# ConvFFN in an eight-core encoder kernel: 256-token tiles, with the down projection accumulated chunk by chunk

## The edit

Both ConvFFN phases call a new function. Its tiles are of 256 tokens, 16 per phase. The halves of four PSUM banks hold all eight down-projection accumulators through a tile; the two up projections of a chunk share one of three further banks, and the last bank serves the norms. The down matmuls of a chunk are issued two chunks later. The last tap's scaling and bias move from ScalarE to GpSimd. Work buffers of a chunk rotate over four. The load and norm of the next tile are issued before the chunks of the present one, with two `xt` buffers. `rmsnorm` and `final_out` take a bank and a width.

```diff
+    def phase_ffn2(self, layer, final=False):
...
+        TF = 256
+        NTF = T // TF
...
+        xt = [ar.alloc([128, 8, TF], F32, f"fxt{k}") for k in range(2)]
+        xn = [ar.alloc([128, 8, TF], BF16, f"fxn{k}") for k in range(2)]
+        sq = ar.alloc([128, 8, TF], BF16, "fsq")
...
+        NR = 4
+        hb = [[ar.alloc([128, TF + 2], F32, f"hb{k}_{br}") for br in range(2)] for k in range(NR)]
+        yb = [[ar.alloc([128, TF], F32, f"yb{k}_{br}") for br in range(2)] for k in range(NR)]
+        actb = [ar.alloc([128, TF], BF16, f"actb{k}") for k in range(NR)]
...
+        accb = self.ps[0:4]
+        ub = self.ps[4:7]
+        nb = self.ps[7]
+        xv = self.XT.ap.rearrange("(c p) t -> p c t", p=128)
+
+        def load_norm(t):
+            x_ = xt[t % 2]
+            S.dma("sync", lambda e: e.dma_start(out=x_.ap, in_=xv[:, :, t * TF:(t + 1) * TF]), reads=[self.XT.b], writes=[x_.b])
+            self.rmsnorm(x_, xn[t % 2], sq, rs[t % 2], 6 + layer, p=nb)
+
+        def down(t, j):
+            a_ = actb[j % NR]
+            for jo in range(8):
+                bank = accb[jo // 2]
+                cs_ = (jo % 2) * TF
+                st = (j == 0 and jo % 2 == 0)
+                S.op("tensor", lambda e, bank=bank, cs_=cs_, jo=jo, st=st, a_=a_, j=j: e.matmul(out=bank.ap[:, cs_:cs_ + TF], lhsT=w_dn.ap[:, j, jo * 128:(jo + 1) * 128], rhs=a_.ap,
+                                                                                       start=st, stop=(j == NH - 1), skip_group_check=True),
+                     reads=[w_dn.b, a_.b], writes=[bank.b])
+
+        load_norm(0)
+        for t in range(NTF):
+            x_ = xt[t % 2]
+            xn_ = xn[t % 2]
+            if t + 1 < NTF:
+                load_norm(t + 1)
+            for j in range(NH):
+                U = ub[j % 3]
+                k = j % NR
+                for br in range(2):
+                    cidx = br * NH + j
+                    h_ = hb[k][br]
+                    y_ = yb[k][br]
+                    col = br * TF
+                    for kc in range(8):
+                        S.op("tensor", lambda e, kc=kc, U=U, col=col, br=br, j=j, xn_=xn_: e.matmul(out=U.ap[:, col:col + TF], lhsT=w_up.ap[:, kc, br * DFF + j * 128:br * DFF + (j + 1) * 128],
+                                                                                  rhs=xn_.ap[:, kc, :], start=(kc == 0), stop=(kc == 7)),
+                             reads=[w_up.b, xn_.b], writes=[U.b])
+                    S.op("scalar", lambda e, h_=h_, U=U, col=col: e.copy(out=h_.ap[:, 2:TF + 2], in_=U.ap[:, col:col + TF]), reads=[U.b], writes=[h_.b])
+                    S.op("gpsimd", lambda e, h_=h_, cidx=cidx: e.tensor_copy(out=h_.ap[:, 0:2], in_=halo.ap[:, cidx, :]), reads=[halo.b], writes=[h_.b])
+                    S.op("gpsimd", lambda e, h_=h_, cidx=cidx: e.tensor_copy(out=halo.ap[:, cidx, :], in_=h_.ap[:, TF:TF + 2]), reads=[h_.b], writes=[halo.b])
+                    S.op("gpsimd", lambda e, h_=h_, y_=y_, cidx=cidx: e.tensor_scalar(out=y_.ap, in0=h_.ap[:, 2:TF + 2], scalar1=cw.ap[:, 2, cidx:cidx + 1], scalar2=cb.ap[:, cidx:cidx + 1],
+                                                                                     op0=ALU.mult, op1=ALU.add), reads=[h_.b, cw.b, cb.b], writes=[y_.b])
+                for tap in (1, 0):
+                    for br in range(2):
...
+                        S.op("vector", lambda e, h_=h_, y_=y_, cidx=cidx, tap=tap: e.scalar_tensor_tensor(out=y_.ap, in0=h_.ap[:, tap:tap + TF], scalar=cw.ap[:, tap, cidx:cidx + 1], in1=y_.ap,
+                                                                                                 op0=ALU.mult, op1=ALU.add), reads=[h_.b, cw.b, y_.b], writes=[y_.b])
...
+                S.op("scalar", lambda e, g_=g_: e.activation(out=g_.ap, in_=g_.ap, func=AF.Gelu_apprx_tanh), reads=[g_.b], writes=[g_.b])
+                S.op("gpsimd", lambda e, g_=g_, u_=u_, a_=a_: e.tensor_tensor(out=a_.ap, in0=g_.ap, in1=u_.ap, op=ALU.mult), reads=[g_.b, u_.b], writes=[a_.b])
+                if j >= 2:
+                    down(t, j - 2)
+            down(t, NH - 2)
+            down(t, NH - 1)
+            for jo in range(8):
+                bank = accb[jo // 2]
+                cs_ = (jo % 2) * TF
+                S.op("vector", lambda e, bank=bank, cs_=cs_, jo=jo, x_=x_: e.tensor_tensor(out=x_.ap[:, jo, :], in0=bank.ap[:, cs_:cs_ + TF], in1=x_.ap[:, jo, :], op=ALU.add),
+                     reads=[bank.b, x_.b], writes=[x_.b])
+            if not final:
+                S.dma("sync", lambda e, t=t, x_=x_: e.dma_start(out=xv[:, :, t * TF:(t + 1) * TF], in_=x_.ap), reads=[x_.b], writes=[self.XT.b])
+            else:
+                self.final_out(t, x_, fsq, frs, otm, p=nb, TN=TF)
+        S.barrier()
```

More of the change, by code:

```diff
@@ L337, in evac, with rmsnorm @@
                      reads=reads, writes=writes)
-    def rmsnorm(self, xt, xn, sq, rs, gidx, nfeat=D):
+    def rmsnorm(self, xt, xn, sq, rs, gidx, nfeat=D, p=None):
         S = self.S
         S.op("scalar", lambda e: e.activation(out=sq.ap, in_=xt.ap, func=AF.Square), reads=[xt.b], writes=[sq.b])
-        p = self.psum()
+        if p is None:
+            p = self.psum()
+        N = xt.ap.shape[2]
         for c in range(8):
-            S.op("tensor", lambda e, c=c: e.matmul(out=p.ap, lhsT=self.onesb.ap, rhs=sq.ap[:, c, :], start=(c == 0), stop=(c == 7)),
+            S.op("tensor", lambda e, c=c: e.matmul(out=p.ap[:, 0:N], lhsT=self.onesb.ap, rhs=sq.ap[:, c, :], start=(c == 0), stop=(c == 7)),
                  reads=[self.onesb.b, sq.b], writes=[p.b])
-        S.op("scalar", lambda e: e.activation(out=rs.ap, in_=p.ap, func=AF.Sqrt, bias=self.epsb.ap[:, 0:1], scale=1.0 / nfeat),
+        S.op("scalar", lambda e: e.activation(out=rs.ap, in_=p.ap[:, 0:N], func=AF.Sqrt, bias=self.epsb.ap[:, 0:1], scale=1.0 / nfeat),
              reads=[p.b, self.epsb.b], writes=[rs.b])
@@ L828, in phase_ffn @@
         S.barrier()
-    def final_out(self, i, xt, sq, rs, otm):
+    def phase_ffn2(self, layer, final=False):
+        S = self.S
+        ar = self.ar
+        ar.reset()
+        TF = 256
+        NTF = T // TF
+        w_up = ar.alloc([128, 8, 2 * DFF], BF16, "w_up")
+        w_dn = ar.alloc([128, NH, D], BF16, "w_dn")
+        self.load_w(w_up, self.ffn_w_up[layer])
+        self.load_w(w_dn, self.ffn_w_down[layer])
+        cw = ar.alloc([128, 3, 44], F32, "cw")
+        cb = ar.alloc([128, 44], F32, "cb")
+        S.dma("sync", lambda e: e.dma_start(out=cw.ap, in_=self.ffn_conv_w[layer]), writes=[cw.b])
+        S.dma("sync", lambda e: e.dma_start(out=cb.ap, in_=self.ffn_conv_b[layer]), writes=[cb.b])
+        xt = [ar.alloc([128, 8, TF], F32, f"fxt{k}") for k in range(2)]
+        xn = [ar.alloc([128, 8, TF], BF16, f"fxn{k}") for k in range(2)]
+        sq = ar.alloc([128, 8, TF], BF16, "fsq")
+        rs = [ar.alloc([128, TF], F32, f"frs{k}") for k in range(2)]
+        NR = 4
+        hb = [[ar.alloc([128, TF + 2], F32, f"hb{k}_{br}") for br in range(2)] for k in range(NR)]
+        yb = [[ar.alloc([128, TF], F32, f"yb{k}_{br}") for br in range(2)] for k in range(NR)]
+        actb = [ar.alloc([128, TF], BF16, f"actb{k}") for k in range(NR)]
+        halo = ar.alloc([128, 44, 2], F32, "halo")
+        S.op("gpsimd", lambda e: e.memset(halo.ap, 0.0), writes=[halo.b])
+        if final:
+            otm = [ar.alloc([128, D], F32, f"otm{k}") for k in range(2)]
+            fsq = ar.alloc([128, 8, TF], BF16, "ffsq")
+            frs = ar.alloc([128, TF], F32, "ffrs")
+        accb = self.ps[0:4]
[40 more added lines that the diff above has]
+                    for br in range(2):
+                        cidx = br * NH + j
+                        h_ = hb[k][br]
+                        y_ = yb[k][br]
+                        S.op("vector", lambda e, h_=h_, y_=y_, cidx=cidx, tap=tap: e.scalar_tensor_tensor(out=y_.ap, in0=h_.ap[:, tap:tap + TF], scalar=cw.ap[:, tap, cidx:cidx + 1], in1=y_.ap,
+                                                                                                 op0=ALU.mult, op1=ALU.add), reads=[h_.b, cw.b, y_.b], writes=[y_.b])
+                g_ = yb[k][0]
+                u_ = yb[k][1]
+                a_ = actb[k]
+                S.op("scalar", lambda e, g_=g_: e.activation(out=g_.ap, in_=g_.ap, func=AF.Gelu_apprx_tanh), reads=[g_.b], writes=[g_.b])
[14 more added lines that the diff above has]
+        S.barrier()
@@ L831, in final_out @@
+    def final_out(self, i, xt, sq, rs, otm, p=None, TN=TS):
         S = self.S
         S.op("scalar", lambda e: e.activation(out=sq.ap, in_=xt.ap, func=AF.Square), reads=[xt.b], writes=[sq.b])
-        p = self.psum()
+        p0 = p if p is not None else self.psum()
         for c in range(8):
[L835 to L838, removed]
+            S.op("tensor", lambda e, c=c: e.matmul(out=p0.ap[:, 0:TN], lhsT=self.onesb.ap, rhs=sq.ap[:, c, :], start=(c == 0), stop=(c == 7)),
```

(20 more changed lines are left out.)

## The computation

```python
def causal_depthwise_conv(x, w):
    K = w.shape[0]
    S = x.shape[1]
    xp = jnp.pad(x, ((0, 0), (K - 1, 0), (0, 0)))
    y = xp[:, 0:S, :] * w[0]
    for tap in range(1, K):
        y = y + xp[:, tap:tap + S, :] * w[tap]
    return y

def conv_ffn(xn, w_up, conv_w, conv_b, w_down):
    h = causal_depthwise_conv(xn @ w_up, conv_w) + conv_b
    g, u = jnp.split(h, 2, axis=-1)
    return (jax.nn.gelu(g) * u) @ w_down

# per layer, last step:
        x = x + conv_ffn(rms_norm(x, ffn_norm[layer]), ffn_w_up[layer], ffn_conv_w[layer],
                         ffn_conv_b[layer], ffn_w_down[layer])
# after both layers:
    return rms_norm(x, final_norm)
```

## Baseline

| | |
|---|---|
| time, median of 2 runs | 11148.11 us (11094.63 to 11201.59) |
| the profiled execution | 11184.12 us, span 11182.5 us on its slowest core |
| share of the span busy | PE 60%, VectorE 35%, ScalarE 31%, GpSimd 10% |
| start of the down projection, layer 0, from the fourth tile | 5398.21, 5592.14, 5784.69, 5978.31, 6169.87 us |
| the same, layer 1, last tiles | 10432.37, 10654.25, 10876.11, 11097.65 us |
| granted TensorE clock, 5398.2 to 6215 us and 9548 to 11182 us | 0.85 and 0.81 |
| one tile of layer 0, 5398.2 to 5592.1 us: up projection on PE | 352 matmuls, 80.3 us busy |
| the same tile: down projection on PE | 176 matmuls, 40.6 us busy |

### Its profile

The page is one execution under the profiler, slowest core; times in us unless marked ns, Lnnn a source line. Parts: engine busy times, 40 slices in busy tenths (PEclk is TensorE's granted clock), DMA queues, the critical chain, the costliest instruction groups (busy, mean ns, idle before and its releaser), DMA issues.

```text
span 11182.5 us, 89974 instructions; the slowest of 8 cores (11105.1 to 11182.5 us)
## 1 busy us (share of the span) xinstructions
PE 6740.5 (60%) x23776; PEld 2382.8 (21%) x23776; DVE 3876.9 (35%) x5022; ACT 3435.0 (31%) x5981; POOL 1115.8 (10%) x2471
## 2 busy tenths in 40 slices
PE   5648878797885666376666456322226663565665
PEld 2212221111111222122222122111112221222222
DVE  2224441213221333233434333444424332433433
ACT  1117754333342111133424122222211111333433
POOL 0000000000000000122313000111110001212221
PEclk7878875555555766677888776555557676887887
DMA  3221110000002111400000211100021114000000
GB/s 96 83 83 39 31 40 2 11 9 3 10 3 45 48 57 38 78 16 31 16 31 16 61 55 55 37 31 31 20 61 46 57 38 78 16 20 26 16 16 23
DMA packets 230912, 410.78 MB, mean 37 GB/s; under 512 B 16076, under 2 KB 115276, under 8 KB 226128
## 3 DMA queue, kind: packets, MB, share of 16 engines
q1 hardware_dynamic: 210256, 336.83, 9.2%
q0 software_dynamic: 20160, 68.20, 3.6%
HBM read 310.85 MB, written 153.91 MB: 42 GB/s over the span
## 4 chain that ended last, share of the span: by engine, by line
PE 42%; DMA 16%; DVE 16%; issue 12%; ACT 8%; POOL 4%; SPq 1%; DVEq 0%; POOLq 0%; ACTq 0%
PE ps L359 13%; PE ps L821 6%; PE ps L616 5%; PE ps L608 5%; PE ps L618 4%; DVE arena L351 2%; DVE arena L812 2%; PE ps L534 2%; PE ps L526 2%; DMA arena<-XT 2%; POOL arena L805 2%; ACT arena L816 2%; DMA arena<-ffn_w_down 1%; ACT arena L341 1%; DMA arena<-ffn_w_up 1%
## 5 line engine op out<-in xcount | busy, mean ns | idle before, releaser
L359 PE MATMUL ps<-arena 128*128 128x512 bf16 (+1 forms) x11072 | 2779.4, 417 | 1506.9 <-DVE arena L351 538.8
L359 PEld LDWEIGHTS ps<-arena 128*128 128x128 bf16 (+1 forms) x11072 | 1145.7, 105 | 3156.3 <-issue 2454.3
L812 DVE SCALAR_TENSOR_TENSOR arena<-arena 128x512 f32<-128x512 f32 x1408 | 995.2, 749 | 1086.5 <-ACT arena L802 570.3
L613 ACT ACTIVATE arena<-ps 128x512 bf16<-128x512 f32 (+3 forms) x1152 | 638.6, 562 | 867.4 <-PE ps L608 680.0
L821 PE MATMUL ps<-arena 128*128 128x512 bf16 x2816 | 672.2, 405 | 337.8 <-POOL arena L817 337.8
L341 ACT ACTIVATE arena<-arena 128x4096 bf16<-128x4096 f32 x48 | 173.6, 3616 | 1718.4 <-DVE arena L719 923.1
L618 PE MATMUL ps<-arena,onesb 128*128 128x512 bf16 (+3 forms) x1152 | 674.8, 586 | 0.0
L608 PE MATMUL ps<-arena 64*128 64x512 bf16 (+3 forms) x1152 | 643.2, 559 | 51.4 <-DMA arena<-DK 30.3
L616 PE MATMUL ps<-arena 128*128 128x512 bf16 (+3 forms) x1152 | 649.6, 564 | 8.7 <-ACT arena L613 8.7
L531 ACT ACTIVATE arena<-ps 128x512 bf16<-128x512 f32 (+3 forms) x1152 | 546.6, 638 | 256.5 <-DVE ps L529 216.8
L344 PE MATMUL ps<-arena,onesb 128*128 128x512 bf16 x384 | 167.8, 616 | 655.7 <-ACT arena L341 627.7
(11 more groups left out here) (184 smaller groups left out, 6385.4 us busy)
## 6 DMA issues: line engine op xcount, KB each, us to landing
arena<-XT SPq DMA_DIRECT2D x40, 2048.0 KB
XT<-arena SPq DMA_DIRECT2D x32, 2048.0 KB
arena<-ffn_w_up POOLq DMA_DIRECT2D x16, 1408.0 KB, 10.6
arena<-x SPq DMA_DIRECT2D x8, 2048.0 KB
arena<-MIX SPq DMA_DIRECT2D x16, 1024.0 KB
out<-arena SPq DMA_DIRECT2D x32, 512.0 KB
arena<-ffn_w_down POOLq DMA_DIRECT2D x44, 256.0 KB, 3.6
VM<-arena SPq DMA_DIRECT2D x8, 1028.0 KB
```

The costliest lines, as they stand in the source:

```text
L359: S.op("tensor", lambda e, kc=kc: e.matmul(out=p.ap[prow:prow + M, 0:N], lhsT=w.ap[:, kc, col0:col0 + M], rhs=xn.ap[:, kc, 0:N], start=(kc ...
L613: S.op("scalar", lambda e: e.activation(out=p_.ap[:, c0:TS], in_=sp.ap[:, c0:TS], func=AF.Exp), reads=[sp.b], writes=[p_.b])
L812: S.op("vector", lambda e, hb=hb, yb=yb, cidx=cidx, tap=tap: e.scalar_tensor_tensor(out=yb.ap, in0=hb.ap[:, tap:tap + TS], scalar=cw.ap[:, ...
```

## A guess before measuring

The prediction took in-order hand-offs between ScalarE, GpSimd and VectorE to bound the ConvFFN, not TensorE. Doubled passes add 1626 us, the rest of the tiles saves 632, net about plus 1000: 12150 us, range 11700 to 12700.

## Measured

New time over old: 1.1049, so slower.

The changed kernel takes 12345.02 us (median of 11 runs, 12239.0 to 12394.61) against 11171.79 us (median of 10) of the kernel before: a ratio of 1.1049, 95% interval 1.1 to 1.1099. It is slower by 1173 us. The forecast was 12150 us with a range of 11700 to 12700 us. Of the 14 runs of the kernel before beside the experiments, 6 in which one half of the chip (cores 0 to 3, or 4 to 7) took over 1% longer at a lower granted clock are left out.

The account below looks back on a forecast made before the run.

Parts of the forecast that it names:

- TensorE does not bound the ConvFFN: Both ConvFFN phases before: a hidden chunk passes every 4.88 us because ScalarE, GpSimd and VectorE hand chunks on in order.
- The length of a pass: Changed chunk loop: about 4.75 us per 256-token pass, against 4.88 us before for 512 tokens.
- TensorE's 24 half-width matmuls need about 2.8 us and stay hidden: Changed chunk loop: TensorE's matmul work per pass, about 2.8 us, fits behind the other engines' pass of about 4.75 us.
- the ring through GpSimd: Changed chunk loop: copies 1.35, two tensor_scalar 1.1, three taps 1.3, GELU 0.45, product with waits 0.75, less overlap: 4.75 us.
- Half the width is not half the time: Chunk operations at 256 columns: tap 0.42 us from 749 ns, product 0.65 us from 1265 ns; the pass does not halve.
- The boundaries: Serial end and start of each of 32 tiles: about 25 us in layer 0, 36 us in layer 1.
- The sum: ConvFFN phases: chunk passes 3344 against 1718 us, plus 1626; the rest 976 against 1608, minus 632; net about plus 1000 us.
- The strongest way to the other side: Chunk loop: much shorter GpSimd operations, pass 3.2 us, time about 11060 us; chances: within 2% 0.05, faster by over 2% 0.03.

## Afterwards

### Why the prediction was right, and which of its steps were off

The forecast was 12150 us, 11700 to 12700 us, slower; measured were 12345 us.

**The main cause.** The 1173 us are chunk passes. A pass is a ring of hand-offs: each engine works in program order, and from one GELU to the next the work goes through ScalarE, GpSimd and VectorE in turn. The change doubled the passes from 352 to 704 and left their length: the pass before was 4.88 us for 512 tokens, and the pass after is 4.94 us on average for 256 (4.63 us at the full granted clock, 4.88 to 4.95 us at 0.81, 5.45 us at 0.50). Three runs split the loss. The old loop, put on 256-token tiles and otherwise left alone, had a pass of 3.32 us and not of 2.44 us, and the kernel took 12025 us, 853 us more than before: that is the width. The new loop with the last tap back on ScalarE and a PSUM bank for each of a chunk's two projections had a pass of 3.38 us and took 11359 us, 666 us less than the narrow old loop: that is the down projection hidden behind the passes, 23 us less of the rest of a tile in layer 0 and 19 us in layer 1. The two additions undone in that run, the last tap on GpSimd and one bank for both projections, bring 11359 to 12345 us: 986 us, with 1.56 us more a pass. 853 - 666 + 986 is the 1173 us. The runs of 12025 and 11359 us are single ones.

**That TensorE does not bound the ConvFFN** was right. It is busy for 66% of a steady stretch of passes after the change, and the order of issue alone (GELU and product one chunk later, the same operations) gave back 784 us.

**The length of a pass**, forecast at 4.75 us, measured 4.94 us on average. The step that failed is "TensorE's 24 half-width matmuls need about 2.8 us and stay hidden". Eight of them are inside a ring, because the value projection writes the bank that ScalarE is still to read for the gate half. The forecast walked only the ring through GpSimd. With gate and value projection in different banks that ring stands alone, at 4.63 us in a kernel of 12234 us, so it was forecast high by 0.12 us. Its terms there: GELU and product 1.35 us up to GpSimd's next copy (forecast 1.2), four small copies 1.15 us (1.35), two `tensor_scalar` with their hand-offs 1.16 us (1.1), taps up to the next GELU 0.97 us (1.3). That their errors cancel to 0.12 us is in part luck. The ring with the matmuls has the same length at a granted clock of 1.00, where eight take 1.03 us, and is 4.88 to 4.95 us at 0.81, where they take 1.21 us and where 417 of the 672 passes inside the tiles ran. The 2.8 us for 24 were short too: sixteen in a row took 1.91 us at 1.00 and 2.27 us at 0.81, so 24 take 2.9 or 3.4 us. The Trainium skill ("PSUM — Partial Sum Buffer", PSUM bank collisions raise a hardware error) says that PSUM is to be guarded by bank and quadrant of 32 partitions, more simply by the bank, and not by the address. Both projections write all 128 partitions, so by that rule the wait is no slip of the kernel's bookkeeping, and it takes another bank to remove it; the timeline has the wait, while no run here tried two engines in a bank at once.

**Half the width is not half the time** was the forecast's main term, and it held for each operation when the tile went from 512 to 256 tokens: tap 749 ns to 482 ns, product 1265 ns to 725 ns, GELU 630 ns to 418 ns, copy 577 ns to 366 ns. The tap loses 267 ns for 256 columns, 1.04 ns each, so 215 ns of it do not depend on the width. The Trainium skill ("VectorE: DVE Perf Modes", The TRN2 errata — SBUF-src ops pay a fixed extra latency per instruction) says that operations reading SBUF pay a fixed cost each, and advises tiles of 512 elements or more. By that rule the trace agrees in kind, and 215 ns is this kernel's number.

**The boundaries**, all of a tile but its passes, were forecast at 25 us in layer 0 and 36 us in layer 1. The changed kernel's tiles took 135.6 and 151.9 us; less 22 passes of 4.94 us that leaves 27 and 43 us. With a bank for each projection, where the passes are of 4.63 us, tiles took 127.6 us and 145.7 us, which leaves 26 and 44 us. So layer 0 was sized about right and layer 1 short by 7 us a tile. In layer 0 the eight residual adds stand in a row behind the last matmul (4.13 us) and the next tile's norm (1.75 and 4.60 us of VectorE) stands ahead of the first chunk's taps. In layer 1 the final norm adds its own square, reciprocal and scalings, and its transposes and copies take turns on the one bank, 8.0 us from 11306.28 us to the last copy's end at 11314.26 us; the forecast had 11 us for all of this, and 16 us is what layer 1 has over layer 0:

```profile
11306.28 1.09 PE L950 MATMUL ps<-ident,arena 128*128 128x128 f32 x4 [9.02 <-DVE arena L941]
11307.51 0.59 ACT L329 COPY arena<-ps 128x512 f32<-128x512 f32 x1 [8.40 <-PE ps L950]
...
11313.57 0.69 DVE L334 COPY arena<-ps 128x512 f32<-128x512 f32 x1 [3.37 <-PE ps L950]
```

**The sum.** Forecast for the ConvFFN tiles: 3344 us of passes and 976 us of the rest, 4320 us. Measured: 16 x 135.6 + 16 x 151.9 = 4600 us, of which 704 x 4.94 = 3478 us are passes and 1122 us the rest. The kernel before had 3332 us, of which 352 x 4.88 = 1718 us were passes and 1614 us the rest, its down projection in it. So the passes cost 1760 us more and the rest gives 492 us back, 1268 us in all. The miss of the forecast is 134 us in the passes and 146 us in the boundaries. The whole kernel lost 1173 us and not 1268 us: the phases outside the ConvFFN, which the change does not touch, were 92 us shorter in the profiled run after than in the one before (4456 us in the place of 4511 us ahead of layer 0's ConvFFN, 3004 us in the place of 3041 us between the two). No such term was in the forecast, and it made the miss look smaller than it is. The two profiles are of different cores, and that is most of it: in the profile before, the stretch ahead of layer 0's ConvFFN is 4443 us on core 5 and 4512 us on core 6. The stretch between the two phases goes with the granted clock: before it was 2990 us on core 0 at 0.644 and 3049 us on core 3 at 0.629.

**The strongest way to the other side** named a pass of 3.2 us and 11060 us. No steady pass that short was seen: the runs with 3.35 us (both the order and the banks changed) and 3.38 us (without the two additions) took 11373 and 11359 us, still above the kernel before. Even at 3.38 us the 704 passes cost 662 us more than the old 352, and the rest of the tiles gives back about 450 us.

### What to carry to other kernels

Before a tile is narrowed to make room for accumulators, walk one pass of its inner loop, the ring of hand-offs from an engine's operation to the same operation of the next chunk, through every queue and every shared buffer, and multiply by the new number of passes. Walk all such rings: here two were of one length at the full clock, and a bank for each projection gave 111 us and the last tap back on ScalarE 226 us, where both together gave 986 us. The cheapest edit is often the order: an operation that ends a chunk's chain, issued after the next chunk's first ones, takes the chain out of the ring. Here that gave 784 us with nothing else changed, and with a bank for each projection besides, the pass fell to 3.35 us, where GpSimd was busy for 92% of a stretch: from there on it is that engine's work that counts.

### What the runs showed of the hardware

In the changed kernel the same steady run of passes had a granted clock of 0.81 in some stretches (5640 to 5680 us) and 1.00, which is 2.4 GHz, in others (11060 to 11085 us), with the same 24 matmuls per pass; eight of 256 columns took 1.21 and 1.03 us. With GELU and product issued one chunk late it was 0.81 and 1.00 as well, with a bank for each projection 0.97 over 5640 to 5680 us. What sets which stretch gets the full clock was not settled. A pass whose ring has matmuls in it changes with it (4.63 to 4.95 us, with the late order 3.45 to 3.98 us). One whose ring has none does not: with a bank for each projection it was 4.63 us at 0.50, 0.81 and 1.00 alike. So single edits look larger or smaller by the clock that the run was granted.

A GpSimd copy of two columns takes 0.18 us, but 0.38 us beside a tap on VectorE: in the run with a bank for each projection GpSimd's second copy was issued at 5645.32 us, while a tap that began at 5645.16 us was under way, and ended with it:

```profile
5645.16 0.49 DVE L908 SCALAR_TENSOR_TENSOR arena<-arena 128x256 f32<-128x256 f32 x1 [2.19 <-POOL arena L901]
...
5645.32 0.38 POOL L900 COPY arena<-arena 128x2 f32<-128x2 f32 x1
```

Such holds are a part of the ring through GpSimd. The Trainium skill ("SBUF — State Buffer", SBUF: two separate sides) says that a VectorE operation with two inputs in SBUF and a GpSimd operation that reads SBUF contend for a shared pair of ports, which the first holds for its whole instruction. The tap is such an operation, and the copy reads SBUF. By that rule the copy cannot do its work before the tap ends at 5645.65 us, and the trace agrees: it ended at 5645.70 us.
